# A shifted split buffer for one weight matrix, and a scratch buffer moved to pay for it

**Profile.** How to read it: one execution, slowest core, us unless ns; L and a number is a source line. 1 busy time by engine, 2 the same in 40 slices (tenths; PEclk the granted TensorE clock), 3 DMA queues, 4 the chain that set the end, 5 groups by cost and what they waited for, 6 DMA issues and landing times.

```text
span 1945.8 us, 34517 instructions
## 1 busy us (share of the span) xinstructions
PE 1918.9 (99%) x15122; PEld 1848.0 (95%) x15122; DVE 1163.6 (60%) x1372; ACT 964.2 (50%) x1211; POOL 0.2 (0%) x4
## 2 busy tenths in 40 slices
PE   8999999999999999999999999999999999999997
PEld 8999999999999999999999999999988889998886
DVE  6777856765766766555656655675544445554554
ACT  6777655554445544444444445465444445444442
POOL 0000000000000000000000000000000000000000
PEclk9999999999999999999999999999999999999999
DMA  8566565666555666666666666466655566665553
GB/s 268 175 194 196 164 208 161 188 185 194 164 156 154 184 200 194 195 192 193 191 197 193 195 195 195 144 214 183 187 190 193 191 192 195 192 196 192 189 193 130
DMA packets 191606, 365.62 MB, mean 188 GB/s; under 512 B 11320, under 2 KB 17760, under 8 KB 191328
## 3 DMA queue, kind: packets, MB, share of 16 engines
q1 hardware_dynamic: 189728, 360.59, 60.5%
q10 hardware_dynamic: 1728, 2.83, 0.4%
HBM read 361.27 MB, written 2.11 MB: 187 GB/s over the span
## 4 chain that ended last, share of the span: by engine, by line
PE 95%; DVE 2%; ACT 1%; issue 1%; DMA 0%; DVEq 0%; ACTq 0%
PE acc L1845 91%; PE misc L1845 4%; DVE w_lo L1256 1%; ACT w_hi L798 1%; DVE hs L1383 0%; DVE xc L1349 0%; DMA stage<-in_a_in 0%; DMA vec<-in_vec 0%; PE misc L2133 0%; ACT t_buf L900 0%; ACT i_buf L886 0%; PE misc L2110 0%; ACT a_buf L895 0%; ACT L895 0%; ACT L886 0%
## 5 line engine op out<-in xcount | busy, mean ns | idle before, releaser
L1256 DVE TENSOR_TENSOR w_lo<-stage,w_hi 128x1024 fp32r<-128x1024 f32 (+1 forms) x681 | 828.4, 1220 | 697.0 <-ACT w_hi L798 696.3
L798 ACT ACTIVATE w_hi<-stage 128x1024 fp32r<-128x1024 f32 (+1 forms) x681 | 715.7, 1057 | 794.6 <-PE acc L1845 768.5
L1845 PE MATMUL acc<-u_hi,w_hi 128*128 128x256 f32 x3056 | 850.7, 278 | 9.4 <-DVE w_lo L1256 6.7
L1845 PE MATMUL acc<-u_lo,w_hi 128*128 128x256 f32 x3056 | 847.2, 277 | 0.0
L1845 PE MATMUL acc<-u_hi,w_lo 128*128 128x256 f32 x3056 | 847.1, 277 | 0.0
L1845 PEld LDWEIGHTS acc<-u_hi,w_hi 128*128 128x128 f32 x3056 | 575.1, 188 | 12.9 <-DVE w_lo L1256 6.7
L1845 PEld LDWEIGHTS acc<-u_hi,w_lo 128*128 128x128 f32 x3056 | 575.6, 188 | 0.0
L1845 PEld LDWEIGHTS acc<-u_lo,w_hi 128*128 128x128 f32 x3056 | 575.4, 188 | 0.1
L1845 PE MATMUL acc<-w_hi,hid_lo 128*128 128x512 f32 x512 | 201.7, 394 | 0.0
L1845 PE MATMUL acc<-w_lo,hid_hi 128*128 128x512 f32 x512 | 200.7, 392 | 0.0
L1845 PE MATMUL acc<-w_hi,hid_hi 128*128 128x512 f32 x512 | 198.7, 388 | 0.0
(11 more groups left out here) (229 smaller groups left out, 2080.7 us busy)
## 6 DMA issues: line engine op xcount, KB each, us to landing
stage<-in_w_up SPq DMA_DIRECT2D x128, 512.0 KB, 3.8
stage<-in_w_down SPq DMA_DIRECT2D x128, 512.0 KB, 4.4
stage<-in_w_in SPq DMA_DIRECT2D x104, 512.0 KB, 3.7
stage<-in_w_gate SPq DMA_DIRECT2D x96, 512.0 KB, 4.3
stage<-in_a_in SPq DMA_DIRECT2D x63, 512.0 KB, 4.4
stage<-in_w_branch SPq DMA_DIRECT2D x48, 512.0 KB, 4.6
stage<-in_a_out SPq DMA_DIRECT2D x32, 512.0 KB, 4.3
stage<-in_ple_gate SPq DMA_DIRECT2D x32, 512.0 KB, 4.1
```

What stands on the lines that cost most here:

```text
L798: e.activation(w_hi[:, buf, a:b], stage[:, slot, a:b], ACT.Copy).then_inc(w_hi_made.up(n, h), 1)
L1256: e.tensor_tensor(w_lo[:, buf, a:b], stage[:, slot, a:b], as32(w_hi[:, buf, a:b]), ALU.subtract).then_inc(w_lo_made.up(n, h), 1)
L1845: return e.matmul(o_, lhs, rhs, start=start, stop=stop, skip_group_check=True)
```

**Old kernel.**

- time, median of 3 runs: 1943.54 us (1942.97 to 1945.37)
- the profiled execution: 1947.96 us, span 1945.8 us
- granted TensorE clock, mean: 0.996
- TensorE matmul (PE) busy: 1918.9 us, 99% of the span
- TensorE weight load (PEld) busy: 1848.0 us, 95%
- VectorE (DVE) busy: 1163.6 us, 60%
- ScalarE (ACT) busy: 964.2 us, 50%
- DMA, mean: 188 GB/s

**Computes.**

```python
def second_block(x, norm_gains, w_in, ..., w_out, w_up, w_down):
    for l in range(DEPTH):
        ...
        gates = jax.nn.sigmoid((h @ w_gate[l]).reshape(B, S, N_BRANCHES, D) + b_gate[l])
        mixed = jnp.sum(gates * up, axis=2) @ w_out[l]
        x = x + rmsnorm(mixed, g[1])
        h = rmsnorm(x, g[2])
        m = jnp.square(jax.nn.relu(h @ w_up[l])) @ w_down[l]   # 2048 -> 8192 -> 2048
        x = x + rmsnorm(m, g[3])
```

**Modification.** The buffers of `w_hi` and `w_lo` grow from 1024 to 1088 fp32 elements a partition, so that each of the four lies 256 bytes further on than it did against the one before it, and `w_lo` and all that comes behind the buffers moves too. Tiles of `w_down`, and only those, are written 16 elements (64 bytes, by the constant in the diff) behind the start of their buffer and read from there. The 2048 bytes that this takes from every partition are found in the last region: the scratch of the first block's recurrent mixer moves down by 2048 bytes, and `gates` takes the place that `score`, `left` and a part of `ahead` had in the attention before it. No instruction is added or taken away, and none changes its size.

```diff
+DOWN_SHIFT = 16
+WPITCH = WCOLS + 64
 N_STAGE = 4
 N_SPLIT = 4
...
         self.last = i + ks == chunk.kts
+        self.shift = DOWN_SHIFT if chunk.kind == "down" else 0
...
-        w_hi = fixed("w_hi", [P, N_SPLIT, WCOLS], F32R)
-        w_lo = fixed("w_lo", [P, N_SPLIT, WCOLS], F32R)
+        w_hi = fixed("w_hi", [P, N_SPLIT, WPITCH], F32R)
+        w_lo = fixed("w_lo", [P, N_SPLIT, WPITCH], F32R)
...
-        o += 4160
+        o += 4160 - 2048
...
-        mask = at("mask", [P, TOK_TILES, T], BF16, o + 3072)
-        ahead = at("ahead", [P, TOK_TILES, T], F32, o + 4096)
+        ahead = at("ahead", [P, TOK_TILES, T], F32, o + 3072)
+        mask = at("mask", [P, TOK_TILES, T], BF16, o + 5120)
...
-        gates = at("gates", [P, 4, T], F32, o + 14336)
+        gates = at("gates", [P, 4, T], F32, o)
...
-                e.activation(w_hi[:, buf, a:b], stage[:, slot, a:b], ACT.Copy).then_inc(w_hi_made.up(n, h), 1)
+                e.activation(w_hi[:, buf, tile.shift + a:tile.shift + b], stage[:, slot, a:b], ACT.Copy
+                             ).then_inc(w_hi_made.up(n, h), 1)
...
-                    e.tensor_tensor(w_lo[:, buf, a:b], stage[:, slot, a:b], as32(w_hi[:, buf, a:b]), ALU.subtract
+                    to = slice(tile.shift + a, tile.shift + b)
+                    e.tensor_tensor(w_lo[:, buf, to], stage[:, slot, a:b], as32(w_hi[:, buf, to]), ALU.subtract
                                     ).then_inc(w_lo_made.up(n, h), 1)
...
-                wh, wl = w_hi[:, buf, :], w_lo[:, buf, :]
+                wh, wl = (w[:, buf, tile.shift:tile.shift + WCOLS] for w in (w_hi, w_lo))
```

**Outcome.** The edit cost 0.7% of the run time.

| | before | after |
|---|---|---|
| time, median of 4 runs each | 1944.45 us (1942.97 to 1946.67) | 1958.08 us (1955.02 to 1962.58) |
| the profiled execution, span | 1945.8 us | 1955.6 us |
| granted TensorE clock, mean | 0.996 | 0.995 |
| PE busy | 1918.9 us | 1928.0 us |
| DVE, ACT busy | 1163.6, 964.2 us | 1163.3, 964.1 us |

The change makes the kernel slower: the ratio to the kernel before is 1.007 (95% interval 1.0055 to 1.0084), which is 10.7 to 16.3 us.

What follows compares the result with a forecast made beforehand. TensorE was taken to bound the kernel, through its matmul pace: 1536 down matmuls saving 3.3 ns each, 5.1 us from 1943.5 us, gave 1938.4 us. It predicted 1938.5 us, between 1927 and 1947.

Steps and rivals of the forecast that it cites:

- TensorE alone sets the end: Whole kernel: the chain is 95% PE, so the change acts only through matmul pace; a split of 1.06 or 1.22 us is hidden.
- the uneven durations of the three kinds of down matmul: Down stage: the three same-shaped matmuls of a group take 388, 392 and 394 ns, and only their operands' places differ.
- the weight load beside the stream: Down stage: small stalls between the moving stream from the split buffers and the weight load of `hid`, depending on both addresses.
- the sum: Down stages: all 1536 matmuls take what the quickest kind takes, saving 3.3 ns each, 5.1 us, giving 1938.4 us.
- the new place could be the worse one: Down matmuls: rival that the shifted phase is worse, no size of its own; slower by over 0.2% got 0.18.
- a price for the 256 bytes: Some 13,300 wide matmuls: rival that the buffers' growth disturbs them, 0.4 ns each, 5.3 us; slower by over 0.2% got 0.18.
- the slow side: Whole kernel: 1949 us if the wide matmuls lose 5.3 us; slower by over 0.2% got 0.18.

**Why the prediction was wrong.**

The main cause of the measured outcome: the 64-byte shift of the moving operand makes every matmul of the two `w_down` stages wait longer for the next, 232.4 in place of 228.9 ns from start to start (5.4 us in 1536 matmuls), and leaves TensorE in a slower pace for the whole up stage between them, 117.8 in place of 113.3 ns (6.8 us). Together 12.2 us of the 13.6 us by which the kernel became slower. With the shift set to 0 and the rest of the change kept, both paces are back and the kernel takes 1944.9 us.

Point by point:

- That TensorE alone sets the end, so that the change can act only through the pace of its matmuls, was right. The split still takes 1220 and 1057 ns, and the wider buffers with the moved scratch take no time: 1944.9 us without the shift, ratio 0.9997 to the kernel before.
- That the uneven durations of the three kinds of down matmul (388, 392 and 394 ns) hang on where the operands lie was right. A shift of 64 bytes takes the pace from 228.9 to 232.4 ns, one of 192 bytes to 226.7, and moving the stationary operand by 64 bytes with the moving one left in place takes it to 226.7 too. That the weight load beside the stream is what stalls it, as the prediction read it, no run shows.
- The step that failed is the sum, by which all 1536 down matmuls take what the quickest of the three kinds takes and save 3.3 ns each, 5.1 us. No row bore on which way the shift would go; the rows showed that places matter, and a sign was read into them. That the new place could be the worse one was named as a rival, but without a price, and 0.18 was all that a slower kernel got. With this shift the matmuls became slower by 3.5 ns: 5.4 us of loss where 5.1 us of gain were forecast. That the two sizes are near each other is luck. For a shift of 192 bytes the sign would have been right and the size too large: 226.7 ns for all three kinds, 2.2 ns less, 3.4 us gained in the down stages. The quickest kind's own distance in the kernel before, 225.8 ns, was one step of an uneven cycle, and no stage in any run kept it.
- What the prediction had no term for is the stage that follows. It gave the wide matmuls a price for the 256 bytes by which the buffers grew, 0.4 ns each, and so put the slow side at 1949 us, which its own upper bound of 1947 us left out. The 256 bytes disturb nothing: the wide stages from 700 to 1000 us have 276 ns before and after. The second up stage became slower because the down stage ahead of it left the stream in another state. Four redundant transposes behind the fourth of that stage's 64 tiles, with its operands left where they were, put its matmuls back from 281 to 276 ns at once and the changed kernel from 1958.1 to 1951.4 us. This second part of the loss is the larger one. The 5.4 us of the down stages alone would already have taken the time past the upper bound of 1947 us.
- The same term would have spoiled a gain. With the shift of 192 bytes the down stages are the quickest that were measured in this layout, and the kernel still takes 1951.3 us: the up stage between them runs at 117.8 ns and costs 6.8 us, twice what they gain.

What stays open: which relation of the two places is the good one. With both operands at the same place modulo 256 bytes the down pace was 226.7 ns in both kernels that had it, and equal distances of 192 bytes gave 228.9 ns in one kernel and 233.3 ns in another. For the wide matmuls, where weights and activations change roles, the same place is the bad one: 120.0 ns in the kernels with 64 unused bytes ahead of the activations, and 120 ns in the kernel before in the few products whose activations lie so, against 113.3 in those that follow. The pace at which a down stage is entered is not the reason for its own, as far as it was varied: the changed kernel enters its first down stage from a stream at 113.3 ns and its second from one at 117.8, and takes 232.4 ns in both. Why a stream keeps one of two paces, and what in the hardware the two reads share, no run shows.

**What to carry to other kernels.**

Where TensorE is busy without a gap, read its pace from start to start, stage by stage, and compare it with twice or half that of other stages: a difference of 2 to 7 ns a matmul is invisible in the busy share (99% before and after) and was worth 12 us here, and 68 us in the kernel before with 64 unused bytes put ahead of its activations. When a layout is changed for room, place the streams' operands at the same offsets modulo 256 bytes as before (with the shift left out, the moves by whole multiples of 256 bytes kept 228.9 and 113.3 ns here) and look at the pace of every stage, not only of the one whose buffers moved. A finding that a layout matters does not say which one is better: that is tried, and the stage behind it is part of the price.

**What was not expected of the hardware.**

A stream of equal matmuls can run at two paces with the same code at the same addresses. The `h` stage of the first block, which comes long before any tile of `w_down`, shows it between executions. First the kernel before, then the changed one, in a stretch from 330 to 400 us:

```profile
L1845 PE MATMUL acc<-h_hi,w_hi x199: 281/281/281, 329.8 to 399.8; 128*128 128x256 f32 x199
```

```profile
L1850 PE MATMUL acc<-h_lo,w_hi x207: 276/276/276, 329.8 to 399.8; 128*128 128x256 f32 x104
```

199 and 207 groups in the same 70 us. The layouts differ by whole multiples of 256 bytes there, and the layout is not the reason: the changed kernel without the shift had 281 ns in this stage, and the kernel before with the four transposes, which come 1200 us later, had 276. This stage and the products that follow it without a break move an execution by some 4 us (936 matmuls at 4.45 ns). The changed kernel's profiled execution came to this stage 1.5 us later than that of the kernel before, and yet 2.4 us earlier to its first down stage, so its span shows less than the medians do.

At the full granted clock, 512 columns took 226.7 to 233.3 ns and 256 columns 113.3 to 120.0 ns from start to start, by placement and state alone. The Trainium skill, in "TensorE: Matmul & The Clock Gate", section "Back-to-back issue gap", gives N / 2.4 + 2.5 ns for the isolated gap at the full clock, which is 215.8 ns for 512 columns and 109.2 for 256; no stage here is as quick. The page also says that in a stream the spacing is set by the weight load and the matmul together, and gives some 131 ns for 512 columns so. These traces, with a weight load ahead of every matmul, differ from that figure: 226.7 ns is the best that they show.

In the kernel before, 64 unused bytes ahead of the activations took the wide stages from 113.3 to 120.0 ns a matmul and made the kernel 3.5% slower. The Trainium skill, in "SBUF — State Buffer", section "Operand start alignment", asks only that an operand start at a multiple of its element size and says that this is about legality and not speed; both layouts here are legal, and the runs show that their speed differs.
